# Gate and up quads of a feed-forward stage staggered side by side in every pair but the first and the last

**Trace summary.** How to read it: one execution, slowest core, us unless ns; L and a number is a source line. 1 busy time by engine, 2 the same in 40 slices (tenths; PEclk the granted TensorE clock), 3 DMA queues, 4 the chain that set the end, 5 groups by cost and what they waited for, 6 DMA issues and landing times.

```text
span 2221.2 us, 27754 instructions
## 1 busy us (share of the span) xinstructions
PE 2152.8 (97%) x9912; PEld 1781.8 (80%) x9912; DVE 1358.8 (61%) x1778; ACT 821.2 (37%) x1447; POOL 1625.8 (73%) x1294
## 2 busy tenths in 40 slices
PE   7999999999999999879999999999999999999997
PEld 5888888888878888768888877888888878888885
DVE  5346554554555443466667564766757567878786
ACT  4324443344344332344434343443434422142223
POOL 6546675667566756768888886988888886878784
PEclk9999999999999999989999999999999999999999
DMA  5322353335333746763434349443434578669772
GB/s 165 87 77 77 119 189 119 124 118 188 122 124 115 227 125 213 250 209 125 175 130 177 133 166 383 142 171 133 171 142 162 197 287 329 257 235 355 270 315 112
DMA packets 223690, 400.55 MB, mean 180 GB/s; under 512 B 16865, under 2 KB 156129, under 8 KB 214593
## 3 DMA queue, kind: packets, MB, share of 16 engines
q1 hardware_dynamic: 196208, 363.59, 46.1%
q10 hardware_dynamic: 27344, 35.20, 4.7%
HBM read 271.85 MB, written 126.88 MB: 180 GB/s over the span
## 4 chain that ended last, share of the span: by engine, by line
PE 56%; DVE 5%; POOL 4%; issue 2%; DMA 1%; ACT 1%; SPq 0%; ACTq 0%; DVEq 0%; POOLq 0%
PE ps L710 18%; PE ps L712 18%; PE ps L711 18%; POOL w_op L647 2%; DVE acc L1932 1%; POOL ring_lo L638 1%; DMA xop<-x_stage 0%; DVE stage L1456 0%; DMA raw<-in_gla_w_out 0%; POOL w_raw L657 0%; POOL ring_hi L635 0%; POOL w_raw L665 0%; DVE xs L1480 0%; PE ps L845 0%; DVE g L1724 0%
## 5 line engine op out<-in xcount | busy, mean ns | idle before, releaser
L647 POOL TENSOR_TENSOR w_op<-w_raw,w_op 128x512 fp32r<-128x512 f32 x330 | 479.6, 1467 | 113.9 <-ACT w_op L1048 111.1
L710 PE MATMUL ps<-x_op,w_op 128*128 128x512 f32 x1232 | 482.9, 392 | 21.8 <-DVE u L1690 19.8
L711 PE MATMUL ps<-x_op,w_op 128*128 128x512 f32 x1232 | 481.7, 391 | 0.0
L712 PE MATMUL ps<-x_op,w_op 128*128 128x512 f32 x1232 | 481.3, 391 | 0.0
L635 POOL TENSOR_SCALAR ring_hi<-raw 128x512 fp32r<-128x512 f32 x256 | 176.8, 691 | 298.7 <-issue 157.9
L638 POOL TENSOR_TENSOR ring_lo<-raw,ring_hi 128x512 fp32r<-128x512 f32 x256 | 353.5, 1381 | 21.4
L1048 ACT ACTIVATE w_op<-w_raw 128x512 fp32r<-128x512 f32 x330 | 202.3, 625 | 383.4 <-POOL w_raw L665 159.9
L710 PEld LDWEIGHTS ps<-x_op,w_op 128*128 128x128 f32 x1232 | 232.7, 189 | 72.5 <-issue 21.5
L712 PEld LDWEIGHTS ps<-x_op,w_op 128*128 128x128 f32 x1232 | 232.7, 189 | 49.1
L711 PEld LDWEIGHTS ps<-x_op,w_op 128*128 128x128 f32 x1232 | 232.7, 189 | 48.0
L710 PE MATMUL ps<-w_op,hid 128*128 128x512 f32 x616 | 240.8, 391 | 4.3 <-issue 2.1
(11 more groups left out here) (201 smaller groups left out, 3969.7 us busy)
## 6 DMA issues: line engine op xcount, KB each, us to landing
hop<-stage SPq DMA_DIRECT2D x154, 512.0 KB, 2.9
hid<-hop SPq DMA_DIRECT2D x70, 1024.0 KB, 9.4
raw<-in_gla_w_in SPq DMA_DIRECT2D x192, 256.0 KB, 3.3
w_raw<-in_ffn_w_gu SPq DMA_DIRECT2D x176, 256.0 KB, 3.9
w_raw<-in_ffn_w_down SPq DMA_DIRECT2D x88, 256.0 KB, 4.5
xop<-x_stage ACTq DMA_DIRECT2D x42, 512.0 KB, 3.7
x_op<-xop SPq DMA_DIRECT2D x36, 512.0 KB, 8.2
raw<-in_gla_w_out SPq DMA_DIRECT2D x64, 256.0 KB, 3.1
```

Source lines behind the costliest of these rows:

```text
L647: pool.tensor_tensor(shaped(q, tile[:, 1, :]), source(q, i), shaped(q, tile[:, 0, :]).bitcast(F32), ALU.subtract).then_inc(op_ready[i], 1)
L710: pe.matmul(out, l_hi, r_hi, start=first, stop=False, skip_group_check=more)
L711: pe.matmul(out, l_hi, r_lo, start=False, stop=False, skip_group_check=more)
L712: return pe.matmul(out, l_lo, r_hi, start=False, stop=last, skip_group_check=more)
```

**Starting point.**

| | before |
|---|---|
| time, median of 3 runs | 2221.62 us (2219.75 to 2222.63) |
| profiled execution: its time, its span | 2222.89 us, 2221.2 us |
| TensorE (PE) busy | 2152.8 us (97%) |
| GpSimd (POOL) busy | 1625.8 us (73%) |
| VectorE (DVE) busy | 1358.8 us (61%) |
| ScalarE (ACT) busy | 821.2 us (37%) |
| granted clock of TensorE | 0.992 |

**Computes.**

```python
def swiglu_ffn(h, w_gu, w_down):
    g, u = jnp.split(h @ w_gu, 2, axis=-1)
    return (jax.nn.silu(g) * u) @ w_down
# in reference(), after the mixer:
h = h + swiglu_ffn(rmsnorm(h, norm_ffn_g[i]), ffn_w_gu[i], ffn_w_down[i]).astype(h.dtype)
return rmsnorm(h, final_norm_g)
```

**Patch.** Pairs 1 to 20 (quads 2 to 41) are treated as pair 10 was: TensorE takes their 14 products in the order `STAGGERED`, where (n, i) is product i of lane n, the second lanes use x1b, u2b and u3b, and ScalarE and VectorE follow the order that they had in pair 10. The waits of `copy_p1` are set to the tiles that each lane now uses. The order of GpSimd's work and the single buffers of `w_op` are as before.

```diff
-        SIDE_BY_SIDE = 2 * NP - 2
+        def side_by_side(q):
+            return 2 <= q < U_QUADS - 2
+
         STAGGERED = [(0, 0), (0, 1), (0, 2), (1, 0), (0, 3), (1, 1), (0, 4), (1, 2), (0, 5), (1, 3), (0, 6), (1, 4), (1, 5),
                      (1, 6)]
 
         def lane_tiles(lane):
-            return (x1b, u2b, u3b) if lane == SIDE_BY_SIDE + 1 else (x1, u2, u3)
+            return (x1b, u2b, u3b) if side_by_side(lane) and lane % 2 == 1 else (x1, u2, u3)
...
-            for q in range(2, U_QUADS):
-                if q == SIDE_BY_SIDE:
-                    for n, i in STAGGERED:
-                        u_product(q + n, i)
-                elif q != SIDE_BY_SIDE + 1:
-                    for i in range(7):
-                        u_product(q, i)
+            for q in range(2, U_QUADS - 2, 2):
+                for n, i in STAGGERED:
+                    u_product(q + n, i)
+            for q in (U_QUADS - 2, U_QUADS - 1):
+                for i in range(7):
+                    u_product(q, i)
...
                 act.wait_ge(prod[0], q + 1)
-                if q > 0 and q != SIDE_BY_SIDE + 1:
-                    act.wait_ge(c21_done, q)
+                if q > 0:
+                    act.wait_ge(c21_done, q - 1 if side_by_side(q - 1) else q)
...
-                if q != 1 and q != SIDE_BY_SIDE + 1:
+                if q != 1 and not (side_by_side(q) and q % 2 == 1):
                     copy_p1(q)
...
-                    if q == SIDE_BY_SIDE:
+                    if side_by_side(q):
                         copy_p1(q + 1)
...
-                elif lane == SIDE_BY_SIDE:
+                elif side_by_side(lane):
                     lane_u2(lane)
```

More of the change, by code:

```diff
@@ L1362, in _ @@
                         op_split(q + 1, i)
-                        if q == SIDE_BY_SIDE + 1 and i == 0:
+                        if side_by_side(q) and i == 0:
                             hidden_hi(pair, 0)
@@ L1367, in _ @@
                 elif q % 2 == 1:
-                    if q != SIDE_BY_SIDE + 1:
+                    if not side_by_side(q):
                         hidden_hi(pair, 0)
```

**Outcome.** New time over old: 1.113, so slower.

The kernel became slower: 2471.07 us (2468.22 to 2473.47), against 2221.64 us before, a ratio of 1.113 with a 95% interval of 1.111 to 1.115. That is 249 us more; the prediction was 2390 us, with 2430 us as its upper end.

What follows compares the result with a forecast made beforehand. GpSimd's in-order work with single w_op buffers was to set the pace: 47 us a turn against 37.75, 9 us for each of 19 steps, 175 us more, giving 2390 us, 8 times in 10 between 2330 and 2430.

Steps and rivals of the forecast that it cites:

- TensorE never waits in the steady part, so there is nothing to win: Gate and up stage, steady part: TensorE 40.00 of 40 us busy, so the change gives it room it does not need.
- Its 4.7 us of standing, put down to the reload of x: TensorE's 4.7 us idle at the x reload, said to hide in the new waits.
- A pair takes 37.75 us, from 178 matmuls in 40 us: TensorE in the gate and up stage: a product of 12 matmuls takes 2.70 us, a pair of 14 products 37.75 us.
- The next quads' operands stand behind the second lane's operand 6 on GpSimd: In-order GpSimd makes the next quad, then three sums and operand 0 of the quad after, before (1,0): 25.5 us.
- GpSimd's operations take 1.29 us where short and 1.75 where long, so the estimate is 47 us a turn in place of 48.4: GpSimd's sixteen operations: all short would give 44 us a turn, the trace's rows 48.4, so 47 was estimated.
- The clock may cost a little after each wait: TensorE's clock, 0.96 where it idled before, may cost a little after each wait; no time was given.
- The strongest way to end not slower: GpSimd catches up within each pair: Gate and up pairs: only the reload stalls would go, giving 2216 us; not slower had chances 0.03 (faster) and 0.02 (within 0.2%).

**Why the prediction failed in size and held in kind.**

**The cause.** Each operand tile `w_op[i]` has one buffer, which GpSimd can fill again only behind product i of the quad before. With the lanes three products apart, a loop thus runs from pair to pair: TensorE's eight products from (1,0) to (0,6), which free the last operand buffer, then GpSimd's sixteen operations in order (the second lane's operand 6, the whole next quad, three sums and operand 0 of the quad after), then (1,0) again. One such turn, from 1258.74 us of the trace on, takes 51.19 us, 25.83 us on TensorE's side and 25.36 us on GpSimd's, where 14 products with no wait take 38.08 us. The 19 turns of the trace average 50.93 us, together 244 us over 19 such pairs; the kernel lost 249 us. With only the distance put from three to five, which leaves four products in the loop, it took 2278.3 us in place of 2471.1 us; with GpSimd's sums cut to an eighth and the rest of each left out, at three apart, 2339.5 us. The chain, then, is the main cause, and the runs show it from both sides. The slow clock behind each wait is the second: with 40 filler matmuls in each wait, whose results nobody reads, the kernel took 2424.5 us, so 46.5 of the 249 us are the clock's. The forecast had the loop right; what failed is the size of two terms of its sum, judged below.

**TensorE never waits in the steady part, so there is nothing to win.** Right: from 1000 to 1300 us it is busy without a gap in the trace of before. Its 4.7 us of standing, put down to the reload of x, are gone there, as forecast. But a wait of the same kind, 4.2 us for u, comes in the last pair, where TensorE again goes from a staggered pair to a sequential one and no x is reloaded, so it goes with that step, and the trace shows no gain.

**A pair takes 37.75 us, from 178 matmuls in 40 us.** Slightly short: the count takes in matmuls that the ends of the stretch cut through, and the matmuls start 0.2267 us apart, 38.08 us a pair. That is 6 us in 19 turns, and it made the forecast of the loss larger, so it did not cause the miss.

**The next quads' operands stand behind the second lane's operand 6 on GpSimd.** Right, and the staggered pair already in the kernel before had given the chain its length: 25.5 us from its trace, 25.36 us after.

**GpSimd's operations take 1.29 us where short and 1.75 where long, so the estimate is 47 us a turn in place of 48.4.** Wrong, and the first of the two mis-sized terms, 1.4 us a turn or 27 us in all. The sum read from the rows of before, 25.5 us of GpSimd and 22.9 us of TensorE, was 48.4 us, and with fillers in the wait and the clock at 1.00 a turn took 48.48 us. The discount took part of the operations to be shorter than in those rows, and they were not: in the chain VectorE works 15.23 of 25.36 us, and sums there still took up to 1.75 us; in the TensorE part of the turn, where VectorE works 6.77 of 25.83 us, GpSimd's operations took 1.27 to 1.30 us each, but that part is not on GpSimd's side of the loop. The Trainium skill, "GPSIMD Engine Reference", section 1, says that GpSimd shares its SBUF interfaces with VectorE, in contention where VectorE has two SBUF inputs. The trace fits that: GpSimd's operations took 1.74 us beside such VectorE operations and 1.28 us while VectorE stood for 5.5 us. No run here took VectorE's operations away.

**The clock may cost a little after each wait.** Wrong in size: nothing was put into the sum for it. Behind the wait of 9.2 us at 1284 us the granted clock was 0.50 for 5.9 us, and the eight products with the hand-over to GpSimd took 25.83 us in place of 22.9, which is 2.9 us. With fillers it was 46.5 us in all, 2.4 us a turn on average. The trace of before had the price already, behind its wait in pair 1, where ten matmuls start 0.43 us apart, some 2 us lost:

```profile
978.43 0.77 PE L710 MATMUL ps<-x_op,w_op 128*128 128x512 f32 x1 [9.31 <-DVE u L1690]
979.00 0.63 PE L711 MATMUL ps<-x_op,w_op 128*128 128x512 f32 x1
```

So the turn of the forecast, 47 us, should have been 48.4 us from the rows, and with the clock's 2.4 us 50.8; the mean turn of the trace is 50.93. The two terms, 27 and 46.5 us, make most of the 81 us by which the time was missed.

**The strongest way to end not slower: GpSimd catches up within each pair.** It did not at three apart. At five apart it did, and the first thing to wait there was another: VectorE's and ScalarE's orders, made for three apart, cost 37.6 us, shown by changing those orders alone (2278.3 to 2240.8 us). Even so, five apart stayed 0.95% over the kernel before.

**What to carry to other kernels.**

Before work of two lanes is interleaved, follow each single buffer round: the products between its fill and its release, plus all that the producing engine must do in order before it can fill the buffer that is needed next, is one turn, and it must be shorter than the consumer's own time. An engine that is busy 85% of a stage, as GpSimd is here, can still set its pace when its work is released in bursts. When a sum is read from rows, keep it, and add to every new wait of TensorE the slow matmuls behind it as the trace of before shows them behind its own waits of like length.

**What the runs showed of the hardware.**

With GpSimd's sums cut to an eighth, TensorE waited 3.5 us in each turn, and the matmuls behind it started 0.43 us apart in place of 0.23. With the lanes four products apart it differed from turn to turn: behind one wait of 2.75 us, at 1198 us, twelve matmuls kept the fast pace and the first seven behind the next wait, of 2.08 us, were slow; behind another of 2.75 us, at 1243 us, the first three kept it and those from the fifth on started 0.43 us apart. With the lanes five apart a wait of 2.55 us came in 19 pairs, and the granted clock fell behind one of them, at 1142 us, where the first six matmuls were slow. Forty matmuls whose results nobody reads, put into each wait of 9.2 us, made the kernel 46.5 us faster than without them.

GpSimd's two-input sums of 128x64 took 0.32 us where those of 128x512 took 1.29, and 0.65 to 0.78 us in other places of the same turn.
